# Modulation columns 2048 to 4095: from tile-packed matmuls to row sums on VectorE

## The chip, the cores and the metric

The kernel runs on one core of one Trainium2 chip, in fp32. The metric is the device time of one execution in microseconds (us); less is better. Inputs, weights and output are in HBM, and everything is loaded within the timed execution.

## What is computed

Two transformer blocks on 256 tokens of width 1024. The first is a hybrid layer: a NSA attention with eight heads and a MoBA attention with eight heads, each gated, merged, projected by `w_o`, normalised and added to x. The second is a block conditioned by a vector c. What matters here is its modulation:

```
mod   = silu(c)     @ w_mod + b_mod          # w_mod: 1024 x 6144
mod_c = silu(c_ctx) @ w_mod + b_mod
sh_a, sc_a, g_a, sh_f, sc_f, g_f = split(mod, 6)      # 1024 columns each
csh_a, csc_a, ...               = split(mod_c, 6)
h  = rmsnorm(x, norm_attn)   * (1 + sc_a)  + sh_a
hc = rmsnorm(ctx, norm_attn) * (1 + csc_a) + csh_a
mix = window attention + latent (MLA) attention of h over hc and h, projected by w_out
x  = x + g_a * mix
h2 = rmsnorm(x, norm_ffn) * (1 + sc_f) + sh_f
x  = x + g_f * moe(h2)      # 16 experts, each takes its top 32 tokens; 96 MB of expert weights
return rmsnorm(x, norm_final)
```

Of `mod_c` only the first 2048 columns are used. `g_a` (columns 2048 to 3071) is needed where the attention output is added to x. `sh_f` (columns 3072 to 4095) is needed by the router and by the experts' inputs.

## The kernel before

Every engine has its instruction stream written out by hand, and they meet only at semaphores. The order of the first 300 us is one list, `DENSE` (line 101), of product groups: a name such as `wa10` is one group of matmuls (or of transposes) that fills one PSUM bank, and its consumers on VectorE and ScalarE. `schedule()` turns the list into steps, and PE, VectorE and ScalarE each walk through the same steps in that order (lines 1592 on PE, 2211 on VectorE, 903 on ScalarE), doing what is theirs and waiting where a semaphore says so. Groups not named in `ROUTER` take banks 0 and 1 in turn, so each of them waits until the one two before it has been copied out.

**Loads.** SyncE (SP) issues the weights in the order of `STREAM` (line 63), slots of 128 x 4096 floats (2 MB), into buffers given by `buffer_of` (line 80): for most of the dense part the two halves of `ring`, called buffers 0 and 1, and `qk`, buffer 4. A slot is issued when the last user of its buffer is done (`released`, line 624), and SP waits in order: whatever stands behind a waiting load waits as well.

**Splitting.** For the large products each slot is split into a high and a low half in a shorter float format, in quarters: ScalarE copies the high part of a quarter (`copy`, line 861), VectorE subtracts it (line 2218), and PE multiplies three pairs of parts (line 1242). A quarter may be overwritten only when PE has used the old one, so the splits of the next slot run beside the last group of the slot before it.

**Modulation before.** `w_mod` columns 0 to 4095 come as eight slots M0 to M7, 2 MB each. `mod_slot` (line 1546, its matmul on line 1557) multiplies each with a 32-column operand that holds silu(c) and silu(c_ctx), four column tiles at a time, into bank 2. `MOD_AFTER` says after which group a slot stands in PE's order: M4 after `cO1`, M5 after `gA11`, M6 after `wa10`, M7 after `wa11`. M0 to M3 are one sum (columns 0 to 2047), M4 to M7 another. At `KEPT_AFTER` VectorE adds the bias and keeps it in `mod` (line 2238), and PE turns it to columns in `modT0` and `modT1` (VectorE copies those on line 2410). The rows of g_a also go from `mod` to a row in HBM (line 805) and come back as `gG`, spread over 128 partitions (line 810).

**Columns 4096 to 6143 before, and now.** These are already made in another way, as 16 turned pieces: piece k is 128 x 1024, w_mod's 128 columns as rows, and VectorE multiplies it with the row of silu(c), kept on all partitions in `csil_row`, and sums (`vector_mod`, line 2197, its instruction on line 2202). Their places are in `VEC_AFTER`, and SP loads them (line 823) into four places, with `VEC_LOADS` saying behind which slot.

**The end.** After the dense part come the window attention, the latent attention (32 units on PE, VectorE, ScalarE and GpSimd), the output product, the router and the experts. The expert slots go to buffers that become free; one of them, D0.3, has a buffer of its own, `spare`, and is issued behind KU0 (line 811). `early_slots` (line 699) issues the experts' loads that need places of the attention.

```
EXPERT_CYCLE = [0, 1, 4, 5, 6, 7, 2, 3, 8]
MOD_AFTER = {"qb1": 0, "cT": 1, "za0": 2, "za1": 3, "cO1": 4, "gA11": 5, "wa10": 6, "wa11": 7}
KEPT_AFTER = {"za1": 0, "wa11": 1}
```

## Time and profile before

| | |
|---|---|
| median of 3 runs | 631.47 us (630.45 to 632.05) |
| the profiled execution: its own time | 630.43 us |
| the profiled execution: its span, first to last instruction | 628.6 us |
| PE matmul busy | 567.9 us, 90% |
| VectorE busy | 298.8 us, 48% |
| ScalarE busy | 213.9 us, 34% |
| moved by DMA | 193.36 MB, mean 308 GB/s |
| mean granted TensorE clock | 0.978 of full speed |

Times in the rows are us from the span's start. "PE L1242 MATMUL bank<-a,b" is an operation of line 1242 that writes the tile `bank`. A bracket such as [0.40 <-DVE tabs L2393] says that the engine sat idle for 0.40 us before it and what released it. In the chain of waits each piece is what the next one waited for, or the instruction before it on its engine. In the timeline of an engine, neighbours of one kind are merged (x4). L numbers are lines of the kernel before. With PE a busy time of nearly the whole stretch only says that its instructions followed one another, since they are pipelined.

### The profile page before, as it was taken

To read this page: it belongs to the slowest core of one execution; us is meant where nothing else is said; L and a number is where in the kernel's file an instruction comes from. 1 tells how busy PE (TensorE), PEld (TensorE's weight loads), DVE (VectorE), ACT (ScalarE), POOL (GpSimd) and SP (SyncE) were. 2 spreads that over 40 slices of the span, in tenths; PEclk is the share of its full clock that TensorE was granted. 3 is DMA by queue.
4 is the path that set the end of the run, shared out by engine and by line. 5 is a ranking of instruction groups with operands and counts; after the bars stand their busy time and mean duration, and the time that the engine had idled before them with its cause. 6 is when DMAs were issued, how large, how long until landed. Compare 5 with 4: busy or idle time off the path is not lost.

```text
span 628.6 us, 8827 instructions
## 1 busy us (share of the span) xinstructions
PE 567.9 (90%) x3510; PEld 373.1 (59%) x3510; DVE 298.8 (48%) x701; ACT 213.9 (34%) x453; POOL 37.2 (6%) x66
## 2 busy tenths in 40 slices
PE   8999999999999999999998999999989875665685
PEld 7988977787867887769774444446353511311232
DVE  2656477765668978664747767126211100100002
ACT  2345444644523622664436755022120100100002
POOL 2000000000000000010003433000000000000000
PEclk9999999999999999999999999999999997879988
DMA  8984973859779977915766533668999999999994
GB/s 356 315 292 153 397 285 134 300 221 398 287 273 431 362 258 273 375 61 227 283 268 270 232 101 135 232 248 331 391 432 383 430 431 427 424 427 430 422 421 187
DMA packets 23325, 193.36 MB, mean 308 GB/s; under 512 B 4211, under 2 KB 5619, under 8 KB 11509
## 3 DMA queue, kind: packets, MB, share of 16 engines
q1 hardware_dynamic: 21732, 190.11, 76.1%
q10 hardware_dynamic: 1552, 2.69, 1.2%
q8 instruction: 28, 0.46, 0.3%
q14 instruction: 13, 0.10, 0.0%
HBM read 191.21 MB, written 1.06 MB: 306 GB/s over the span
## 4 chain that ended last, share of the span: by engine, by line
PE 64%; DMA 21%; DVE 6%; ACT 3%; SPq 2%; issue 2%; POOL 1%; ACTq 0%; POOLq 0%; DVEq 0%
PE bank L1242 26%; DMA lat<-in_stream 7%; PE bank L1219 6%; DMA x_sb<-in_stream 5%; PE bank L1906 5%; PE bank L1230 5%; DMA tz<-in_stream 5%; DMA ring<-in_stream 3%; PE bank L1842 2%; PE bank L1288 2%; PE bank L1770 2%; SPq L835 2%; PE bank L1705 2%; PE bank L1557 2%; PE bank L1828 2%
## 5 line engine op out<-in xcount | busy, mean ns | idle before, releaser
L1242 PE MATMUL bank<-weight_parts,u_parts 128*128 128x512 f32 (+1 forms) x384 | 116.6, 386 | 0.8 <-DVE weight_parts L2218 0.4
L1242 PEld LDWEIGHTS bank<-weight_parts,u_parts 128*128 128x128 f32 x384 | 69.9, 188 | 17.1 <-issue 1.8
L2218 DVE TENSOR_TENSOR weight_parts<-ring,weight_parts 128x1024 fp32r<-128x1024 f32 x56 | 66.5, 1222 | 24.0 <-ACT weight_parts L861 21.9
L861 ACT ACTIVATE weight_parts<-ring 128x1024 fp32r<-128x1024 f32 x56 | 57.2, 1055 | 14.4 <-PE bank L1242 14.3
L1242 PE MATMUL bank<-weight_parts,x_parts 128*128 128x512 f32 (+1 forms) x128 | 48.3, 378 | 0.0
L1242 PE MATMUL bank<-u_parts,weight_parts 128*128 128x256 f32 x192 | 36.5, 286 | 1.1 <-DVE weight_parts L2218 1.0
L1201 POOL TENSOR_TENSOR small<-small 128x1 f32<-128x1 f32 (+1 forms) x14 | 8.5, 606 | 487.1 <-DVE small L2021 230.9
L923 ACT ACTIVATE sp<-sp,small 128x128 f32<-128x128 f32 (+1 forms) x48 | 21.3, 444 | 32.0 <-DVE small L2127 32.0
L1242 PEld LDWEIGHTS bank<-u_parts,weight_parts 128*128 128x128 f32 x192 | 30.4, 191 | 2.6 <-issue 1.4
L1149 ACT ACTIVATE sp<-bank 128x512 f32<-128x512 f32 x4 | 2.4, 597 | 73.0 <-PE bank L1906 73.0
L1242 PE MATMUL bank<-x_parts,weight_parts 128*128 128x256 f32 x96 | 27.1, 283 | 0.0
L1242 PEld LDWEIGHTS bank<-weight_parts,x_parts 128*128 128x128 f32 x128 | 24.0, 188 | 4.6
L1906 PE MATMUL bank<-ring,tz 128*32 128x512 f32 x122 | 18.8, 714 | 8.7 <-DMA ring<-in_stream 8.5
L2623 DVE SCALAR_TENSOR_TENSOR sp<-sp,bank 128x512 f32<-128x512 f32 x4 | 2.7, 686 | 50.2 <-ACT sp L1149 50.2
L2625 DVE TENSOR_TENSOR sp<-sp,bank 128x512 f32<-128x512 f32 x4 | 2.8, 688 | 45.6 <-PE bank L1906 45.6
L1219 PE MATMUL bank<-ident,sp 128*128 128x128 f32 x152 | 22.2, 283 | 1.2 <-DVE sp L2190 1.2
L861 ACT ACTIVATE mo<-bank 128x512 f32<-128x512 f32 (+3 forms) x20 | 10.7, 543 | 31.4 <-PE bank L1242 16.9
L1906 PE MATMUL bank<-parts,tz 128*32 128x512 f32 x112 | 15.4, 680 | 6.3 <-DMA parts<-in_stream 6.3
L1219 PEld LDWEIGHTS bank<-ident,sp 128*128 128x128 f32 x152 | 16.8, 143 | 6.7 <-issue 2.8
L1828 PEld LDWEIGHTS bank<-modr,rows 128*128 128x128 f32 x128 | 15.0, 191 | 7.9 <-issue 6.9
L2122 DVE CUSTOM_DVE_ANT_0 sp<-bank,tabs 128x128 f32<-128x128 f32 (+1 forms) x48 | 14.3, 354 | 9.6 <-PE bank L1618 9.4
L1242 PEld LDWEIGHTS bank<-x_parts,weight_parts 128*128 128x128 f32 x96 | 18.4, 191 | 0.0
(368 smaller groups left out, 1058.7 us busy)
## 6 DMA issues: line engine op xcount, KB each, us to landing
ring<-in_stream SPq DMA_DIRECT2D x35, 2048.0 KB, 9.1
qk<-in_stream SPq DMA_DIRECT2D x9, 2048.0 KB, 13.0
parts<-in_stream SPq DMA_DIRECT2D x9, 2048.0 KB, 19.9
tabs<-in_stream SPq DMA_DIRECT2D x6, 2048.0 KB, 16.8
mo<-in_stream SPq DMA_DIRECT2D x5, 2048.0 KB, 27.2
vvc<-in_stream SPq DMA_DIRECT2D x4, 2048.0 KB, 23.2
vvc<-in_vecs SPq DMA_DIRECT2D x12, 512.0 KB, 8.3
parts<-in_stream SPq DMA_DIRECT2D x6, 1024.0 KB, 34.7
```

What stands on the lines that cost most here:

```text
L835: eng.dma_start(slot_columns(name, a, b), stream[n, :, a:b]).then_inc(last_in[h][i], 16)
L861: ins = act.activation(dst, src, ACT.Copy, scale=scale)
L923: ins = act.activation(k, k, ACT.Exp, bias=nm[:, u % 2, 2 * b + q:2 * b + q + 1], accum_out=sums[:, u, 2 * b + q:2 * b + q + 1])
L1219: return pe_.transpose(dst, src, ident[0:n, 0:n])
L1230: ins = pe_.matmul(o, lhs(c), rhs(c), start=(c == 0), stop=(c == chunks - 1))
L1242: ins = pe_.matmul(o, lhs(a, c, i), rhs(b, c, i), start=(c == 0 and n == 0), stop=(c == chunks - 1 and n == 2))
L1288: ins = pe_.matmul(D_(name)[:, S * i:S * i + S], w[:, c, col:col + P], u32[:, c, :], start=(c == 0 and i == 0), stop=(c == KC - 1 and i == 1))
L1557: ins = pe_.matmul(MB[32 * j:32 * j + 32, :], csil[:, c, :], w[:, k, 512 * j:512 * j + 512], start=(c == 0), stop=(c == KC - 1), tile_posi ...
L1828: ins = pe_.matmul(o[:, i * P:(i + 1) * P], rn[:, t, c * P:(c + 1) * P], oh[:, t, g * P:(g + 1) * P], start=(t == 0), stop=(t == TOK - 1))
L1906: ins = pe_.matmul(bank[b][32 * e:32 * e + 32, :], xs[:, c, e * CAP:(e + 1) * CAP], w[e][k], start=(c == 0), stop=(c == KC - 1), tile_posi ...
L2122: ins = dve.tensor_tensor_reduce(spn[:, u % 2, b, P * q:P * q + w], src, table[:, h, P * q:P * q + w], 1.0, -3e38, ALU.add, ALU.max, mx[:, ...
L2218: dve.tensor_tensor(quarter(low, name, q), quarter(slot(name), name, q), quarter(high, name, q).bitcast(F32), ALU.subtract).then_inc(split ...
```

## The change

- M4 to M7, their 64 matmul instructions, their bias sum, the group `modT1` and `KEPT_AFTER["wa11"]` go. w_mod's columns 2048 to 4095 now come as 16 turned pieces of 512 KB, numbered 0 to 15: 0 to 7 are sh_f, 8 to 15 are g_a. Each is one multiply-and-sum on VectorE (`early_vector_mod`), at the places of `EARLY_VEC_AFTER`, behind the dense work of that name.
- The pieces are loaded from ScalarE's queue, at the places of `EARLY_VEC_LOADS`, into two halves of the unused part of `spare`: load n waits until piece n-2 has been summed.
- Without M4 to M7 the stream has four slots less, and the slots after W8 change buffers.
- D0.3, which needs all of `spare`, moves from behind KU0 into `early_slots`, and `gG` with it.
- g_a is now a column (8 values for each partition). It goes to HBM from there, behind the issue of OUT1.
- ScalarE issues the window mask at `xa11`, not at `xa01`; the router's shift sums wait for `shift_known`.
- One bias load of 256 KB goes; the small load `vec_bias` grows from 8 to 16 KB.

```diff
-STREAM = (["W0", "W1", "W2", "W3", "W4", "M0", "WC", "W5", "M1", "W6", "M2", "W7", "M3", "W8", "M4", "W9", "M5",
-           "WA", "M6", "W10", "M7", "W11", "WB", "C0", "WO0", "C1", "WO1", "X2", "KU0",
+STREAM = (["W0", "W1", "W2", "W3", "W4", "M0", "WC", "W5", "M1", "W6", "M2", "W7", "M3", "W8", "W9",
+           "WA", "W10", "W11", "WB", "C0", "WO0", "C1", "WO1", "X2", "KU0",
            "X1", "X0", "QU", "KU1", "OUT0", "OUT1"]
...
-LATE = {"C0": 0, "WO0": 4, "C1": 1, "WO1": 0, "KU0": 1, "X2": 4, "X1": 1, "X0": 0, "QU": 1, "KU1": 0, "OUT0": 2, "OUT1": 3}
+LATE = {"W10": 4, "W11": 1, "WB": 0, "C0": 4, "WO0": 1, "C1": 4, "WO1": 0, "KU0": 1, "X2": 4, "X1": 1, "X0": 0, "QU": 1, "KU1": 0, "OUT0": 2, "OUT1": 3}
...
-MOD_AFTER = {"qb1": 0, "cT": 1, "za0": 2, "za1": 3, "cO1": 4, "gA11": 5, "wa10": 6, "wa11": 7}
+MOD_AFTER = {"qb1": 0, "cT": 1, "za0": 2, "za1": 3}
-KEPT_AFTER = {"za1": 0, "wa11": 1}
+KEPT_AFTER = {"za1": 0}
...
-VEC_LOADS = {"W9": [0, 1], "M7": [2, 3], "W11": [4, 5], "WO0": [6, 7, 8, 9], "C1": [10, 11], "WO1": [12, 13, 14, 15]}
+EARLY_VEC_AFTER = {"cS": [0], "cP": [1, 2], "cO1": [3, 4], "gA10": [5], "modT0": [6], "wa00": [7], "wa10": [8], "gB00": [9],
+                   "ck0": [10], "cc1": [11, 12], "ckv10": [13], "xa12": [14, 15]}
+EARLY_VEC_LOADS = {"kb1": [0, 1], "za0": [2], "zb0": [3, 4], "gA00": [5, 6], "gA01": [7], "modT0": [8], "wa00": [9],
+                   "wa10": [10], "gB00": [11], "ck1": [12], "wo10": [13, 14], "ckv11": [15]}
+VEC_LOADS = {"W9": [0, 1], "W10": [2, 3], "W11": [4, 5], "WO0": [6, 7, 8, 9], "C1": [10, 11], "WO1": [12, 13, 14, 15]}
...
+        early_vec_at = [view(spare, 2048, 1024), view(spare, 3072, 1024)]
...
                 load_piece("D0.2", 1)
+                load_piece("D0.3", 0)
+                eng.wait_ge(gate_row_out, 16)
+                eng.wait_ge(vec_used, N_VEC)
+                eng.dma_start(gG, gate_row.to_broadcast([P, D])).then_inc(gate_row_in, 16)
...
-                if name == "WO0":
-
-                    eng.wait_ge(mod_kept, 2)
-                    for h in range(2):
-                        eng.dma_start(gate_row[:, 512 * h:512 * h + 512], mod[32 * h:32 * h + 1, :]).then_inc(gate_row_out, 16)
-                if name == "KU0":
-
-                    eng.wait_ge(gate_row_out, 32)
-                    eng.wait_ge(vec_used, 13)
-                    eng.dma_start(gG, gate_row.to_broadcast([P, D])).then_inc(gate_row_in, 16)
-                    load_piece("D0.3", 0)
+                if name == "OUT1":
+
+                    eng.wait_ge(gate_ready, 1)
+                    eng.dma_start(gate_row.rearrange("o (p c) -> p (o c)", p=P), mc[:, 0, 16:24]).then_inc(gate_row_out, 16)
...
+                elif kind == "early vec load":
+                    if n >= 2:
+                        eng.wait_ge(early_vec_used, n - 1)
+                    eng.dma_start(early_vec_at[n % 2], A["early_vecs"][n]).then_inc(early_vec_in[n % 2], 16)
...
-                        if name == "xa01":
-
-                            kept(eng, "modT1")
-                            eng.wait_ge(gate_row_out, 32)
+                        if name == "xa11":
+
+                            eng.wait_ge(early_vec_used, N_EARLY_VEC)
                             eng.wait_ge(vec_used, N_VEC)
                             eng.dma_start(modr[:, 0:1024], A["window_mask"]).then_inc(wmask_in, 16)
...
+            def early_vector_mod(k):
+
+                if k == 0:
+                    eng.wait_ge(cond_row_in, 16)
+                eng.wait_ge(early_vec_in[k % 2], 16 * (k // 2 + 1))
+                a = 24 if k < 8 else 16
+                dve.tensor_tensor_reduce(early_vec_at[k % 2], early_vec_at[k % 2], csil_row, 1.0, 0.0, ALU.mult, ALU.add,
+                                         mc[:, 0, a + k % 8:a + k % 8 + 1]).then_inc(early_vec_used, 1)
+                if k % 8 == 7:
+                    eng.wait_ge(early_vec_used, k + 1)
+                    dve.tensor_tensor(mc[:, 0, a:a + 8], mc[:, 0, a:a + 8], vec_bias[:, a - 16:a - 8], ALU.add)\
+                       .then_inc(shift_known if k == 7 else gate_ready, 1)
```

## Rows read from the trace of the kernel before

**Rows 1.** Busy us in stretches: PE, PEld, DVE, ACT, POOL; then PE clock, DMA share, GB/s

```profile
180.00:200.00 20.00, 19.60 (x104) 13.31 (x104) 14.74 (x25) 5.21 (x6) 0.66 (x1) 1.00 1.01 425
200.00:220.00 20.00, 20.00 (x99) 16.78 (x98) 17.45 (x26) 13.33 (x20) 0.04 (x1) 1.00 0.93 376
...
480.00:520.00 40.00, 32.42 (x264) 13.18 (x256) 4.82 (x9) 3.18 (x7) 0.00 (x0) 1.00 1.00 426
```

**Rows 2.** The chain of waits, 174 to 206 us: start, us, what

```profile
174.61 1.85 PE bank L1557 x16
...
192.90 1.85 PE bank L1557 x16
194.75 11.15 PE bank L1242 x48
```

**Rows 3.** The chain of waits, 136 to 149 us

```profile
136.92 1.07 ACT weight_parts L861
...
142.90 0.70 DVE mo L2388
...
143.65 5.73 PE bank L1242 x24
```

**Rows 4.** The chain of waits, 109 to 120 us

```profile
109.11 8.45 DMA ring<-in_stream
...
117.61 1.93 PE bank L1557 x16
```

**Rows 5.** The instructions that use modr: one piece of 128x1024, min/median/max ns

```profile
L2202 DVE CUSTOM_DVE_ANT_0 vvc<-vvc,modr x12: 1215/1219/1226, 185.6 to 248.0; 128x1024 f32<-128x1024 f32 x12
```

**Rows 6.** VectorE's timeline, 177 to 228 us: start, us, line, operation [idle before]

```profile
177.99 0.18 DVE L2132 RECIPROCAL small<-small 128x4 f32<-128x4 f32 x1 [1.02 <-PE bank L1651]
...
181.23 0.69 DVE L2393 SCALAR_TENSOR_TENSOR tabs<-mo,bank 128x512 f32<-128x512 f32 x1 [0.46 <-DVE small L2416]
...
188.10 0.69 DVE L2157 SCALAR_TENSOR_TENSOR ybl_parts<-bank,yb_parts 128x512 fp32r<-128x512 f32 x1 [1.24 <-ACT yb_parts L861]
...
203.01 5.25 DVE L2218 TENSOR_TENSOR weight_parts<-qk,weight_parts 128x1024 fp32r<-128x1024 f32 x4 [1.52 <-ACT weight_parts L861]
...
227.56 0.69 DVE L2400 SCALAR_TENSOR_TENSOR mo<-mo,bank 128x512 f32<-128x512 f32 x1 [2.14 <-PE bank L1242]
```

**Rows 7.** Line 823, all 16 of its loads of 512 KB

```profile
DMA to landing us min/median/max: 3.6/7.2/14.6
```

**Rows 8.** VectorE's timeline, 256 to 298 us

```profile
256.46 3.85 DVE L2218 TENSOR_TENSOR weight_parts<-ring,weight_parts 128x1024 fp32r<-128x1024 f32 x3
...
263.17 3.83 DVE L2218 TENSOR_TENSOR x_low<-qk,x_high 128x832 fp32r<-128x832 f32 x4
267.63 0.15 DVE L2021 TENSOR_SCALAR small<-small 128x1 f32<-128x1 f32 x1 [0.63 <-ACT sp L872]
...
297.72 0.29 DVE L2066 TENSOR_TENSOR sp<-mo,lat 128x128 f32<-128x128 f32 x1 [4.88 <-ACT mo L861]
```

**Rows 9.** The chain of waits, 276 to 298 us

```profile
276.28 1.24 DVE x_sb L2057
...
277.54 1.37 DVE tz L2044 x4
...
281.89 14.80 PE bank L1242 x72
296.71 0.34 ACTq L1048
```

**Rows 10.** SP's timeline, 336 to 364 us

```profile
336.18 0.44 SPq L697 DMA_DIRECT2D lat<-in_stream  x1
...
363.23 0.80 SPq L697 DMA_DIRECT2D late_slot<-in_stream  x2
```

**Rows 11.** Busy us in a stretch, columns as in Rows 1

```profile
355.00:363.00 8.00, 8.00 (x48) 3.70 (x48) 5.60 (x16) 6.45 (x19) 3.80 (x8) 1.00 0.01 5
```

**Rows 12.** DMA issues: out<-in, queue, count, KB each, median us to landing

```profile
modr<-in_window_mask ACTq DMA_DIRECT2D x1, 512.0 KB, 8.8
```

More of the change, by code:

```diff
@@ L87, in buffer_of @@
         return 5
-    return (n - (n > 2)) % 2 if n < SECOND else LATE.get(STREAM[n], (0, 4, 1)[(n - SECOND) % 3])
+    return (n - (n > 2)) % 2 if n < SECOND else LATE.get(STREAM[n], 0)
 BUFFER = [buffer_of(n) for n in range(len(STREAM))]
@@ L113 @@
         "gx4", "gx5", "gx6", "gx7"]
-ROUTER = {"xT10": 2, "xT11": 3, "rB": 4, "cxT00": 2, "cxT01": 3, "cxT10": 4, "cxT11": 5, "mT01": 2, "modT1": 4, "mT11": 4,
+ROUTER = {"xT10": 2, "xT11": 3, "rB": 4, "cxT00": 2, "cxT01": 3, "cxT10": 4, "cxT11": 5, "mT01": 2, "mT11": 4,
           "hT00": 6, "hT01": 5, "lq0": 2, "lq1": 3, "lk0": 2, "lk1": 3, "afT": 0, "slT": 1,
@@ L181, in schedule @@
             out.append(("vec", k))
+        for k in EARLY_VEC_AFTER.get(name, []):
+            out.append(("early vec", k))
+        for k in EARLY_VEC_LOADS.get(name, []):
+            out.append(("early vec load", k))
         if name in ROUND_AFTER:
@@ L243, in build @@
         rope = lat[:, 1792:2176]
-        small = sb("small", 1216)
+        small = sb("small", 1232)
         spare = sb("spare", SLOT)
@@ L400, in build @@
         csil_row = view(modr, 512, 1024)
-        bias = [view(tabs, 3072, 512), view(lat, 1024, 512)]
+        bias = view(tabs, 3072, 512)
+        early_vec_at = [view(spare, 2048, 1024), view(spare, 3072, 1024)]
         vec_at = [view(vc, 3072, 1024), view(vc, 4096, 1024), view(vv, 0, 1024), view(pt, 0, 1024)]
@@ L450, in build @@
         shift_part = tiny(1)
-        vec_bias = tiny(N_VEC)
+        vec_bias = tiny(N_EARLY_VEC + N_VEC)
         csil_col = tiny(KC)
@@ L502, in build @@
         wmask_in = sem("wmask_in")
-        bias_in = [sem(f"bias_in{i}") for i in range(2)]
+        bias_in = sem("bias_in")
         out_done = sem("out_done")
@@ L524, in build @@
         vec_used = sem("vec_used")
+        early_vec_in = [sem(f"early_vec_in{i}") for i in range(2)]
+        early_vec_used = sem("early_vec_used")
+        gate_ready = sem("gate_ready")
+        shift_known = sem("shift_known")
         cond_row = nc.dram_tensor("cond_row", (1, D), F32, kind="Internal").ap()
@@ L790, in _ @@
                     eng.dma_start(tabs[:, 0:8 * CAUSAL], A["nsa_table"]).then_inc(nsa_table_in, 16)
-                    for i in range(2):
-                        eng.dma_start(bias[i], A["mod_bias"][:, 512 * i:512 * i + 512]).then_inc(bias_in[i], 16)
+                    eng.dma_start(bias, A["mod_bias"][:, 0:512]).then_inc(bias_in, 16)
                 if name == "W5":
@@ L1306, in shift_sums @@
             def shift_sums(name):
-                kept(eng, "modT1")
+                eng.wait_ge(shift_known, 1)
                 eng.wait_ge(const_in, 16 * (len(constants) + 1))
@@ L1550, in mod_slot @@
                     eng.wait_ge(cond_ready, 1)
-                if n % 4 == 0 and n:
-                    eng.wait_ge(mod_kept, n // 4)
                 w = slot(f"M{n}").rearrange("p (k n) -> p k n", k=2)
@@ L2236, in _ @@
                     eng.wait_ge(mod_used, 4 * n + 4)
-                    eng.wait_ge(bias_in[n], 16)
-                    dve.tensor_tensor(mod, MB[:, :], bias[n], ALU.add).then_inc(mod_kept, 1)
+                    eng.wait_ge(bias_in, 16)
+                    dve.tensor_tensor(mod, MB[:, :], bias, ALU.add).then_inc(mod_kept, 1)
                 elif kind == "vec":
                     vector_mod(n)
+                elif kind == "early vec":
+                    early_vector_mod(n)
                 elif kind == "ya":
@@ L2754, in stream_of @@
     wm = chunks(a["w_mod_2"][0])
-    for n in range(8):
+    for n in range(4):
         flat[f"M{n}"] = wm[:, 2 * (n % 4):2 * (n % 4) + 2, 2048 * (n // 4):2048 * (n // 4) + 2048].reshape(P, -1)
```

11 lines of the change are left out of this document (7 added, 4 removed), and 2 rows, old and new, of the table DENSE.

## The prediction

> **What bounds the kernel now.** I read the busy time by stretches first. From 180 to 220 us PE is busy 39.6 of 40 us and DMA moves 376 to 425 GB/s; VectorE is busy 32.2 of 40 [rows 1]. So this stretch goes at PE's pace, with VectorE close behind: 7.8 us of room. In 480 to 520 us the DMA share is 1.00 at 426 GB/s [rows 1]: the experts go at the weights' pace. But an expert load starts when a place comes free, and the first places come free from the attention and the first experts' products. So what the dense part loses or gains arrives at the end in full; no bytes are saved (4 x 2 MB become 16 x 512 KB) that could shorten the last stretch.
>
> The chain of waits came next. After 174 us it runs through line 1557 three times, for M5, M6 and M7 (the first and the last of the three stand here), 1.85 us each, and the next products follow at once [rows 2]. M4 is not in it. There the chain goes from ScalarE's split of W8 to VectorE's copy after cO0 at 142.90 and only then to PE at 143.65 [rows 3]; M4 filled a wait.
>
> **The change, part by part.** Signs are the shift of the chain against before; a minus is a gain. The times are those of the profiled execution: span 628.6, own time 630.43, so 1.8 lie around the span, and its own time is 1.04 under the median of 631.47. I apply the shift to the median.
>
> *M4 goes*: 0. VectorE's copy at 142.90 does not depend on it [rows 3]; PE idles 1.85 us instead. Pieces 0 to 5 stand behind cS, cP, cO1 and gA10, where VectorE has room for them: 0.
>
> *Piece 2's load* is issued by ScalarE behind za0, at about 108 us. M3 is issued at 109.11, takes 8.45 us, and PE takes it up at 117.61 as soon as it lands [rows 4]. 512 KB at 425 GB/s are 1.2 us of all DMA engines. Ends: 0, if the piece goes through before M3's data begin; +1.2, if all of it is ahead of or among them. I take +0.5, since it is issued 1 us before M3. It is passed on: from here to 137 us PE has no gap.
>
> *M5 goes, piece 6 comes.* One piece is 1.22 us [rows 5], 1.15 when it follows another instruction closely. VectorE waited 1.02 us for PE at 177.99 and copied wa00 out at 181.23 [rows 6]; wa10 needs that bank. With M5 gone the wait of 1.02 goes, but not more, as VectorE was busy with a split until then. Then modT0's copies and piece 6 (+1.2) stand before wa00's copy. Sum: +0.2 at wa10, where PE's own sum would give -1.85.
>
> *M6 goes, pieces 7 and 8 come.* VectorE now does wa00's copy, piece 7, ybT0's low part, wa10's copy, old piece 0, new piece 8, ybT1's low part. ScalarE must load piece 9 before its copy of ybT0, and that load waits for piece 7; it must load piece 10 before its copy of ybT1, and that load waits for piece 8. Behind the waiting load stand ybT0's and ybT1's high parts; VectorE waits for those, and wa01 and wa11 for VectorE. Worked through: wa10 ends at 185.2; piece 0 until 187.1; piece 8 until 188.2; ScalarE's issue and high part (0.35 + 0.6) until 189.3; low part 0.7. wa11 starts at 190.0, as it did before. M6's 1.85 us is lost, and so is the old slack of 1.24 us at 188.10 [rows 6].
>
> This holds if piece 8 has landed by 187.1. Its load can be issued only when piece 6 is done, at 181.8. The fastest load of that size took 3.6 us, the median 7.2, the slowest 14.6 [rows 7]. W11 and two pieces, 3 MB, are issued ahead of it from 176 on (SP waits there for the last attention product, which VectorE's row at 177.99 [rows 6] shows). 3.5 MB at 426 GB/s are 8.6 us; with the fixed part of the fastest load (3.6 less 1.2 us of data) it lands at 187.1. So no wait, without any margin. Ends: 0 and, by the row of the window mask (8.8 us, below), +3.5.
>
> *M7 goes*: -1.85 [rows 2]. gB00 starts at 192.9 instead of 194.75: of three slots this one is kept.
>
> *Pieces 9 and 10.* Piece 9 comes behind the context's norm, and ScalarE's load 11 waits for it ahead of the split of W11. VectorE had 1.52 us of room before that split at 203.01 and 2.14 at 227.56 [rows 6]. The split ends 0.85 later than before, the next one (WB) is then done without a gap by 220.9, wb00's copy, pieces 6, 7 and 10 follow, and wb10's copy is at 226.5 instead of 227.56. So of -1.85 there is -1.1 left; the pieces took 0.75. Ends: 0 and +1.8.
>
> *Pieces 11 and 12* stand behind cc1 and ahead of WO1's split, which began at 256.46 [rows 8]. wo01's quarters still come in time, by 0.1 to 0.5 us each. But VectorE's work is one chain from there: WO1's split, clT, X2's split (3.83 us from 263.17), the norm at 267.63, before which it had 0.63 us of room [rows 8]; and ScalarE can copy wo01 only behind its half of X2's split. +1.0, which leaves -0.1. Ends: 0 and +2.3. X2's load, which now waits for cc1 on PE, is issued at 252.8 and lands by about 260: before its split.
>
> *Piece 13* stands behind ckv10. VectorE's chain there has no room at all: x_sb at 276.28, hT00 at 277.54, and so on to PE's xa02 at 281.89 [rows 9]. +1.15; ends +1.1 and +1.3.
>
> *Pieces 14 and 15* fall in VectorE's wait of 4.88 us before 297.72 [rows 8]: 0. The window mask's issue, 0.34 us in the chain at 296.71 [rows 9], leaves the chain: -0.35. modT1's transposes and copies are beside it: 0.
>
> *D0.3 and gG* (2.5 MB, 5.9 us at 425 GB/s) are now issued behind the load at 336.18; the next loads are at 363.23 [rows 10], and from 355 to 363 the DMA share was 0.01 [rows 11]. They fit: 0. The gate row is stored and read back meanwhile. One bias load less near 39 us: 0, at best -0.3.
>
> Sum: +0.5 -0.1 (that is +0.2 -0.35 -1.7 +0.75 +1.0) +1.15 -0.35 = +1.2. By the profiled execution 631.6; against the median **632.7**. PE's 7.4 us of removed matmuls become 1.85 us of gain and the rest idle time.
>
> The load of piece 8 is the place where a rule and a row differ. The window mask, also 512 KB and also from ScalarE's queue, beside two 2 MB slots on SP's, took 8.8 us [rows 12], which is the time in which all that was outstanding goes through. The Trainium skill (DMA: Bandwidth & Descriptors, Queues, rings and completion order) says that each DMA engine takes turns between the queues packet by packet. By that alone, as an estimate, a piece beside SP's queue would get half the engines and land in about 5 us, the forecast would stand, and the slow rival below would have no base; by the row it would be 3.5 us worse.
>
> **The rivals.** *PE's time is kept.* VectorE's 7.8 us of room in 180 to 220 us take the pieces of that stretch (6 to 9: 4.9 us) and PE keeps M5 to M7. For it: the busy sum. Against it: the room is in bits of 0.3 to 2 us [rows 6] and the pieces stand in front of bank copies. -5.55 +0.5 +1.15 -0.35 = -4.25: 627.2. Its own range is 624.5 to 630.
>
> *ScalarE's queue is held up by a late piece* (the slower side). Piece 8 lands 8.8 us after its issue, at 190.6; the copy of ybT1, wa11 and all after it wait. It decides from a landing later than 5.3 us, and each us beyond that costs one. Here +3.5: 636.2. For it: the median of 7.2 us [rows 7] is already beyond the point. Against it: those loads stood behind more bytes.
>
> *D0.3 does not fit*: its load holds up those at 363.23, which the experts want much later. At worst the whole 5.9 us less the 8 us gap, so nothing; with gG late, +1: 633.7.
>
> **How the numbers follow.** Chances: forecast 0.47 (own range 630.5 to 634.8), PE's time kept 0.27, a late piece 0.20, D0.3 0.03, others 0.03. The likeliest gives 632.7. The range takes in most of the faster rival and the late piece at its price: 626.0 to 636.4. About 0.3% (1.9 us) is what a measurement can tell from no change, so the limits are 629.6 and 633.4. The forecast gives 0.30 within, 0.15 above and 0.02 below; the faster rival 0.24 below and 0.03 within; the late piece 0.20 above. With the rest: faster 0.28, the same 0.36, slower 0.36.
>
> **What would show it.** Right: PE idle for about 2 us before gA00; wa10 released by VectorE at about the old time; wa11 at about 190.0; gB00 some 1.3 us earlier than 194.75 (the 0.5 of M3 included); ck1 0.6 earlier; xa02 1.5 to 1.6 later than 281.89; then a constant shift to the end. Wrong: line 1557's time gained in full at ck1 (the first rival); VectorE waiting for a DMA at piece 8 with ScalarE idle ahead of ybT1 (the second); a gap on DMA or SP near 363 us that reaches PE (the third).

## The result, and the profile after

The changed kernel took 634.26 us (median of 14 executions, 632.7 to 640.36), the kernel before on the same chips 630.29 (14 executions): a ratio of 1.008, 95% interval 1.0057 to 1.0102 (the ratios here are worked out from all executions; the two medians alone give 1.006). It is slower by 0.8%, 4 to 5 us. The forecast had +1.2 us. The profiled execution took 637.64 us, one of the longer ones, with a span of 635.7, 7.1 more than before.

To see where the time went I took the start of the same instruction in both traces. The shift at the window attention's last weights, 302.53 us before and 309.55 after, is +7.02, and from there it stays nearly constant to the end (+7.1 in the span). So, as forecast, everything happens in the first 303 us. These are TensorE's waits that are new or longer (PE's timeline: start, us, operation, the idle time before it and what ended it):

```profile
119.91 1.92 PE L1568 MATMUL bank<-ring,small 128*32 128x512 f32 x16 [2.14 <-DMA ring<-in_stream]
...
145.95 0.73 PE L1255 MATMUL bank<-weight_parts,u_parts 128*128 128x512 f32 x2 [2.03 <-DVE mo L2414]
...
185.50 0.74 PE L1255 MATMUL bank<-weight_parts,ya_parts 128*128 128x512 f32 x2 [1.43 <-DVE tabs L2419]
...
193.91 0.74 PE L1255 MATMUL bank<-weight_parts,ya_parts 128*128 128x512 f32 x2 [1.55 <-DVE ybl_parts L2168]
...
264.53 0.70 PE L1255 MATMUL bank<-weight_parts,u_parts 128*128 128x512 f32 x2 [1.76 <-DVE weight_parts L2242]
...
286.88 1.95 PE L1232 MATMUL bank<-ident,rows 128*128 128x128 f32 x8 [2.59 <-DVE rows L2479]
```

In this order they are M3, gA00 (117.61 and 143.65 before [rows 3, 4]), wa10, wa11, wo01 and hT00's turns. All but wo01 were in the forecast as places of a wait or of a delay; of wo01 it said that the split's quarters would come in time. What was not in it at all shows in the stretches behind the second and the last of them (the stretch's length, then the busy us of PE, PEld, DVE, ACT and POOL, TensorE's granted clock, DMA share, GB/s):

```profile
144.00:146.00 2.00, 0.05 (x1) 0.06 (x1) 1.83 (x8) 1.72 (x7) 0.00 (x0) 1.00 0.00 0
146.00:148.00 2.00, 2.00 (x7) 1.62 (x8) 2.00 (x4) 0.00 (x0) 0.00 (x0) 0.75 0.42 35
148.00:150.00 2.00, 2.00 (x7) 1.52 (x6) 1.92 (x3) 0.00 (x0) 0.00 (x0) 0.50 0.82 322
150.00:152.00 2.00, 2.00 (x9) 1.62 (x8) 0.00 (x0) 0.00 (x0) 0.00 (x0) 0.90 1.01 381
...
286.00:288.00 2.00, 1.12 (x6) 1.12 (x7) 1.93 (x3) 0.00 (x0) 0.00 (x0) 0.74 0.78 264
288.00:290.00 2.00, 2.00 (x8) 1.95 (x7) 1.93 (x7) 1.14 (x4) 0.00 (x0) 0.50 1.13 481
290.00:292.00 2.00, 2.00 (x11) 1.97 (x10) 1.25 (x2) 1.00 (x3) 0.00 (x0) 0.91 0.91 387
```

TensorE is idle from 144 to 146 (busy 0.05 of 2 us), and after that its granted clock is 0.50 of full speed, the lower of its two levels (1.2 and 2.4 GHz), for about 3 us; the kernel before had 1.00 in all these stretches. The first fall costs 1.63 us, the second 1.24.

The third part is VectorE, behind cc1 (its timeline):

```profile
254.14 1.23 DVE L2213 CUSTOM_DVE_ANT_0 vvc<-vvc,modr 128x1024 f32<-128x1024 f32 x1 [5.32 <-DMA vvc<-in_vecs]
...
260.87 1.22 DVE L2228 CUSTOM_DVE_ANT_0 spare<-spare,modr 128x1024 f32<-128x1024 f32 x1
...
262.01 1.22 DVE L2228 CUSTOM_DVE_ANT_0 spare<-spare,modr 128x1024 f32<-128x1024 f32 x1
...
263.16 4.63 DVE L2242 TENSOR_TENSOR weight_parts<-ring,weight_parts 128x1024 fp32r<-128x1024 f32 x4
```

One of the *old* pieces is waited for 5.32 us; behind it come three more old pieces, then the new pieces 11 and 12, and WO1's split, which began at 256.46 [rows 8], begins at 263.16.

The shifts add up step by step. "Again" is the profile of the first experiment, the same kernel once more (span 635.0). Each cell is the step's own share: the shift at its end less the shift at its beginning.

| up to the start of (before, after, again) | forecast | after | again |
|---|---|---|---|
| M3 (117.61, 119.91, 118.34): all up to M3's landing | +0.5 | +2.30 | +0.73 |
| gA00 (143.65, 145.95, 144.39): M4 gone | 0 | 0 | +0.01 |
| gA00, 4 us on (147.63, 151.56, 149.97): clock | none | +1.63 | +1.60 |
| wa10 (181.97, 185.50, 183.92): M5 gone, piece 6 | +0.2 | -0.40 | -0.39 |
| wa11 (190.02, 193.91, 192.40): M6 gone, pieces 7, 8 | -0.35 | +0.36 | +0.43 |
| gB00 (194.68, 196.87, 195.37): M7 gone | -1.7 | -1.70 | -1.69 |
| wb00 (218.38, 221.32, 219.83): pieces 9, 10 | +0.75 | +0.75 | +0.76 |
| hT00 begun (274.55, 279.81, 279.21): pieces 11, 12 | +1.0 | +2.32 | +3.21, a clock fall of 1.56 in it |
| hT00's turns (280.69, 286.88, 286.29): piece 13 | +1.15 | +0.93 | +0.94 |
| xa12 (290.09, 297.52, 295.69): clock | none | +1.24 | 0 |
| 302.53, 309.55, 307.73: 14, 15, window mask | -0.35 | -0.41 | -0.40 |
| sum | +1.2 | +7.02 | +5.20 |

The first row is more than M3's landing. At the slot before it, M2, the shift was already +0.23 (107.13, then 107.36) and, in the profile taken again, +0.87 (108.00), mainly because PE had waited longer for M1 (0.85 and 1.54 us, before 0.26). M3's own share is thus +2.07 and, again, -0.14.

The theory to test: the schedule's order loses the time (an old piece's load behind a held queue, pieces in front of what TensorE waits for, ScalarE's loads that wait for a piece) and the holes it leaves let the clock fall. The rival: the work itself costs, 16 pieces of VectorE's time and 8 MB through the DMA engines in another form, wherever they stand.

### The profile page after: what moved, and what is told of

Read it like the earlier page. It is cut to its first block, busy times and chain, and to the rows that moved or that the text cites. A ratio compares the mean times of both kernels' runs of the same rounds, so it can differ in the third digit from the quotient of the medians.

```text
span 635.7 us, 8730 instructions
## 1 busy us (share of the span) xinstructions
PE 565.0 (89%) x3442; PEld 373.6 (59%) x3442; DVE 316.3 (50%) x732; ACT 213.4 (34%) x453; POOL 37.2 (6%) x66
## 4 chain that ended last, share of the span: by engine, by line
PE 30%; DMA 16%; DVE 3%; SPq 3%; ACT 3%; issue 1%; POOL 1%; POOLq 0%; DVEq 0%; ACTq 0%
DMA lat<-in_stream 7%; DMA x_sb<-in_stream 5%; PE bank L1917 5%; PE bank L1255 5%; DMA tz<-in_stream 4%; PE bank L1232 3%; SPq L845 3%; PE bank L1243 2%; PE bank L1853 2%; PE bank L1781 2%; PE bank L1716 2%; PE bank L1839 2%; PE bank L1963 1%; PE bank L1675 1%; PE bank L1680 1%
## 5 line engine op out<-in xcount | busy, mean ns | idle before, releaser
L2242 DVE TENSOR_TENSOR weight_parts<-ring,weight_parts 128x1024 fp32r<-128x1024 f32 x60 | 70.8, 1221 | 24.8 <-ACT weight_parts L871 23.4
L871 ACT ACTIVATE weight_parts<-ring 128x1024 fp32r<-128x1024 f32 x60 | 61.1, 1054 | 16.8 <-PE bank L1255 12.1
L2228 DVE CUSTOM_DVE_ANT_0 spare<-spare,modr 128x1024 f32<-128x1024 f32 x16 | 19.2, 1220 | 0.6 <-DMA spare<-in_early_vecs 0.5
```

The source lines that it names most:

```text
L871: ins = act.activation(dst, src, ACT.Copy, scale=scale)
L2228: dve.tensor_tensor_reduce(early_vec_at[k % 2], early_vec_at[k % 2], csil_row, 1.0, 0.0, ALU.mult, ALU.add, mc[:, 0, a + k % 8:a + k % 8 + ...
L2242: dve.tensor_tensor(quarter(low, name, q), quarter(slot(name), name, q), quarter(high, name, q).bitcast(F32), ALU.subtract).then_inc(split ...
```

## The experiments

### The changed kernel once more

No edit.

> The changed kernel itself, unchanged, to see which of the lost times come back in another execution. Theory 1 (the losses belong to the schedule): the time is again 0.8% (about 4 to 6 us) over the kernel before; in the profile TensorE again finds a hole of about 2 us before gA00 (2.03 us in the profile of after), and its granted clock falls after it (0.50 in the stretch 148:150 against 1.00 before the change), and again after the hole ahead of xa02 (0.50 in 288:290). M3 waits again about 2 us for its slot. Theory 2 (the profiled execution of after was a chance one, 637.6 us against a median of 634.3): one or both of the clock falls are missing, and the time is then 1.2 to 1.6 us lower for each one missing. What tells them apart is the granted clock of these two stretches.

Measured: 635.70 us against 629.89, ratio 1.0089 (1.0055 to 1.0122). The hole before gA00 is there (2.04 us) and the clock falls behind it. The second fall came at another place, behind wo01's wait of 1.82 us, and there was none behind the hole of 2.60 us ahead of hT00:

```profile
144.00:146.00 2.00, 1.61 (x5) 1.33 (x6) 2.00 (x5) 0.16 (x1) 0.00 (x0) 0.74 0.03 2
146.00:148.00 2.00, 2.00 (x7) 1.51 (x6) 2.00 (x5) 0.00 (x0) 0.00 (x0) 0.50 0.96 262
...
264.00:266.00 2.00, 2.00 (x8) 1.55 (x7) 2.00 (x3) 0.00 (x0) 0.00 (x0) 0.60 0.94 401
266.00:268.00 2.00, 2.00 (x7) 1.59 (x6) 2.00 (x6) 1.55 (x2) 0.00 (x0) 0.54 0.99 418
...
288.00:290.00 2.00, 2.00 (x12) 1.99 (x11) 1.93 (x6) 1.55 (x4) 0.00 (x0) 1.00 0.97 414
```

M3 landed in time here; its start is late by what PE had waited for M1:

```profile
81.03 1.92 PE L1568 MATMUL bank<-ring,small 128*32 128x512 f32 x16 [1.54 <-DMA ring<-in_stream]
```

So the waits on VectorE belong to the schedule; which hole the clock falls behind, and M3's landing, differ between executions.

### Sixteen turns in M4's hole, and the same once more

```diff
                 if kind == "dense":
                     dense(n)
+                    if n == "cO1":
+                        eng.wait_ge(mod_kept, 1)
+                        unread(16, MB)
```

> After cO1, where the change took the slot M4 away and left TensorE idle for 2.03 us, TensorE does 16 turns of a matrix that nobody reads (into the bank of the modulation, once it is kept); everything else is as in the changed kernel. Theory 1 (the idle hole is what lets TensorE's clock fall): the granted clock of the stretch behind gA00 stays at 1.00, the 128x512 matmuls there stay at 0.39 us instead of 0.63, gA00 starts as late as in the changed kernel (the hole's end is set by VectorE's mo), and from pv 10 on everything is 1.6 us earlier: 1.6 us under the changed kernel, 0.25%. Theory 2 (the clock falls for a reason of the chip's own, whatever stands in the hole): granted clock 0.5 again at about 148, time unchanged. Theory 3 (what TensorE lost here is only cover for VectorE, so it is caught at wa10 or wa11): clock 1.00, but wa11 starts at the same time as in the changed kernel (193.9), and the end does not move.

> The kernel with the 16 turns alone, once more with more rounds, since its profiled execution (633.4 us) and its other times (637.5 to 640.4) were far apart. Theory 1 (the turns give 1.6 us, the three long times were chance): median 1 to 2 us under that of the changed kernel, 633 to 634.5 us. Theory 2 (the turns cost in most executions): median again 637 to 639 us; the profile then has to show where, if it is of such an execution: a wait or a low clock that neither the changed kernel's nor the first profile of this kernel has.

Measured: the first took 638.15 us (ratio 1.0142, 1.0112 to 1.0173; only 4 executions, 633.41 to 640.38), the second 635.92 (1.0091, 1.0055 to 1.0126). In both profiles the hole is 0.29 us and the clock stays; the first one:

```profile
144.00:146.00 2.00, 2.00 (x10) 1.66 (x9) 2.00 (x5) 0.00 (x0) 0.00 (x0) 1.00 0.83 256
146.00:148.00 2.00, 2.00 (x10) 1.51 (x9) 0.44 (x1) 0.00 (x0) 0.00 (x0) 1.00 1.04 414
...
282.00:284.00 2.00, 2.00 (x10) 1.97 (x9) 1.97 (x7) 0.59 (x2) 0.00 (x0) 0.50 0.94 399
```

Without the hole the 1.6 us are kept as far as wo01. Since the clock did not fall behind every hole, two profiles without a fall do not yet show that the hole is its cause; what supports it is that between 100 and 345 us all twelve falls in the fourteen profiles stand right behind a hole of 1.76 us or more, and none elsewhere. But the clock fell behind hT00's hole in both, and the times did not come down: 1.0091 is no less than the changed kernel's 1.0089, and neither of the two medians expected for the second (633 to 634.5, or 637 to 639) came. A gain from the turns alone is not shown, and why the first version took 637.5 to 640.4 in three of four executions stays open: its profile is of the fourth (633.41).

### Piece 2's load one group later

```diff
-EARLY_VEC_LOADS = {"kb1": [0, 1], "za0": [2], "zb0": [3, 4], "gA00": [5, 6], "gA01": [7], "modT0": [8], "wa00": [9],
+EARLY_VEC_LOADS = {"kb1": [0, 1], "za1": [2], "zb0": [3, 4], "gA00": [5, 6], "gA01": [7], "modT0": [8], "wa00": [9],
```

> Piece 2 of the new ones is loaded behind za1 instead of za0 on ScalarE's queue, so that slot M3's transfer is alone on its way. Theory 1 (piece 2's transfer of 0.5 MB shares the DMA engines with M3's last part, and M3 lands 2.1 us later for it): M3's first matmul starts 2 us earlier than in the changed kernel (117.9 instead of 119.9 us), and gA00 and the end follow by up to 2 us, unless VectorE's mo before gA00 holds them. Theory 2 (M3 is late because of all the bytes issued before it, pieces 0 and 1 among them): M3 starts within 0.5 us of where the changed kernel has it. A later landing of piece 2 itself can hold VectorE before za1's split, which would show as a DMA wait of VectorE there.

Measured: 635.85 us, ratio 1.0087 (1.0062 to 1.0112), as the kernel once more. PE did not wait for M3, but nor did it there, so this run alone can't tell the theories apart. All profiles together say more. In the ten with the loads up to M3 unedited, its start shifted by +2.30, +0.73, +0.25, -1.18, -0.99, -0.72, +0.05, +2.96, +1.84 and -0.54 us: +0.47 in the mean. Only a part of that is M3's landing. Counted from M2's start, M3's own share runs from -0.14 to +2.09, +0.77 in the mean; the rest was there before M2. M3's load took 8.0 to 10.5 us in these ten (8.45 before the change), and PE waited for it in six. In the three profiles where piece 2's load stands behind M3's or is cut to 4 KB (here, the next section's second kernel and the last kernel below) it took 7.8, 8.1 and 7.9 us, and PE never waited. The means, 9.2 and 7.9 us, are apart by the 1.2 us that piece 2's 512 KB take. That agrees with theory 1, but three profiles do not show it: M3 also came in time in four of the ten.

### VectorE's sums on 8 columns; sums and loads on 8 columns

```diff
-dve.tensor_tensor_reduce(early_vec_at[k % 2], early_vec_at[k % 2], csil_row, 1.0, 0.0, ALU.mult, ALU.add,
+dve.tensor_tensor_reduce(early_vec_at[k % 2][:, 0:8], early_vec_at[k % 2][:, 0:8], csil_row[:, 0:8], 1.0, 0.0, ALU.mult, ALU.add,
```

The rest of each sum is left out, so these kernels only measure time. In the second kernel also

```diff
-eng.dma_start(early_vec_at[n % 2], A["early_vecs"][n])
+eng.dma_start(early_vec_at[n % 2][:, 0:8], A["early_vecs"][n][:, 0:8])
```

> The sixteen new pieces on VectorE multiply and sum only 8 of their 1024 columns; all loads stay. The output is thereby without the rest of the sums of the shift and of the gate. This takes away 16 x 1.2 us of VectorE's time and leaves what the loads cost and what the TensorE slots M4 to M7 gave back. Theory 1 (VectorE's in-order pieces cost some 3 to 4 us of the end at wa10, wa11, wo01, hT00 and xa02, the rest of the loss comes from M3's landing and the clock falls): 3.5 to 5 us under the changed kernel, at or slightly below the kernel before (629 to 631 us). Theory 2 (the loads, by contention and by the old pieces being late, make most of the loss): not more than 1.5 us under the changed kernel, and the wait of 5.3 us of VectorE on the old piece's load stays with its 1.8 us at wo01.

> The sixteen new pieces load, multiply and sum only 8 of their 1024 columns, so that both the DMA bytes (8 MB of the 193) and VectorE's time are away; the output is without the rest of the sums of the shift and the gate. The kernel that left out only VectorE's time took 631.7 us (ratio to before 1.001). Theory 1 (the new loads' bytes cost M1's and M3's landing and the old pieces' some tenths each, but VectorE's time made most of the loss): 0.5 to 1.5 us under that one, 630 to 631. Theory 2 (TensorE's lost four slots, 4 x 1.85 us, show once nothing else is in the way): 3 to 5 us under it, 626 to 628. Theory 3: the same as that one within 0.5 us, since loads in those stretches are covered.

Measured: 631.72 us, ratio 1.0011 (0.9985 to 1.0036), and 628.01 us, ratio 0.9964 (0.9948 to 0.998). Beside 1.0089 for the kernel once more, VectorE's time is worth some 0.8% where it stands, as expected, and the bytes another 0.5%, more than the 0.5 to 1.5 us expected. PE's timeline of the first, at wa10, wa01 and wa11:

```profile
182.39 0.74 PE L1255 MATMUL bank<-weight_parts,ya_parts 128*128 128x512 f32 x2 [0.37 <-DVE tabs L2419]
186.19 0.73 PE L1255 MATMUL bank<-weight_parts,ya_parts 128*128 128x512 f32 x2 [0.34 <-DVE tabs L2419]
190.81 0.74 PE L1255 MATMUL bank<-weight_parts,ya_parts 128*128 128x512 f32 x2 [1.60 <-DVE ybl_parts L2168]
```

wa10's wait is down from 1.43 to 0.37, but wa11's is unchanged. Its cause, from ScalarE's and then VectorE's timeline of this kernel:

```profile
181.77 1.02 ACTq L947 DMA_DIRECT2D spare<-in_early_vecs  x2
...
189.43 0.60 ACT L871 ACTIVATE yb_parts<-bank 128x512 fp32r<-128x512 f32 x1 [6.00 <-DVE small L2228]
```

```profile
188.84 0.17 DVE L2228 CUSTOM_DVE_ANT_0 spare<-spare,modr 128x8 f32<-128x8 f32 x1 [1.56 <-DMA spare<-in_early_vecs]
```

Piece 8's load is issued at 181.77 and VectorE takes it up at 188.84, 7.1 us later; ScalarE's next load waits for that piece, and the copy of ybT1 stands behind the load. With the bytes away too, wa11 waits only 0.65. A wait made of one queue behind another survives a faster engine.

Behind cc1 the first of these kernels tells two causes apart. VectorE's timeline, then PE's at wo01:

```profile
249.79 1.23 DVE L2213 CUSTOM_DVE_ANT_0 vvc<-vvc,modr 128x1024 f32<-128x1024 f32 x1 [4.97 <-DMA vvc<-in_vecs]
```

```profile
259.00 0.73 PE L1255 MATMUL bank<-weight_parts,u_parts 128*128 128x512 f32 x2 [0.25 <-ACT rows L871]
```

VectorE still waits 4.97 us for the old piece, but wo01 waits 0.25 us, as before the change, and from wb00 to hT00 the shift changes by -0.03 us, where the changed kernel loses 2.32. So the late old piece alone costs nothing here; the loss needs the 2.3 us of pieces 11 and 12 behind it.

### The order of the later half, first try, without and with the turns

```diff
-                   "ck0": [10], "cc1": [11, 12], "ckv10": [13], "xa12": [14, 15]}
+                   "ck0": [10], "cc1": [11, 12], "hT11": [13], "xa12": [14, 15]}
-                    "wa10": [10], "gB00": [11], "ck1": [12], "wo10": [13, 14], "ckv11": [15]}
+                    "wa10": [10], "gB00": [11], "ck1": [12], "wo10": [13, 14], "hT11": [15]}
-VEC_LOADS = {"W9": [0, 1], "W10": [2, 3], "W11": [4, 5], "WO0": [6, 7, 8, 9], "C1": [10, 11], "WO1": [12, 13, 14, 15]}
+VEC_LOADS = {"W9": [0, 1], "W10": [2, 3], "W11": [4, 5], "WO0": [6, 7, 8, 9], "C1": [10, 11, 12, 13], "WO1": [14, 15]}
```

> Two edits of order alone: all four of the old pieces 10 to 13 are loaded right behind C1's weights (instead of 12 and 13 behind WO1's), and the new pieces 13 and 15 stand behind hT11's work and load instead of ckv10's and ckv11's, so that nothing stands ahead of the scaled rows that hT00 waits for. Theory 1 (VectorE works in order, so a late load and a piece ahead of hT00 push the end): VectorE's wait of 5.0 to 5.6 us for the old piece's load goes down to 1.5 us or less, wo01's wait for the split from 1.8 us to 0.5 or less, and the hole before hT00 from 2.60 to 1.45 us: 1.4 + 1.15, some 2.5 us under the changed kernel, and another 1.2 where TensorE's clock then does not fall after hT00. Theory 2 (what is lost there is given back later, since the loads of the experts are the bound behind 345 us): the profile shows those waits gone, and the time stays within 0.5 us of the changed kernel.

> The two edits of the run before, and the 16 turns on TensorE in the hole that slot M4 left. Theory 1: the 16 turns keep TensorE's clock at 1.00 behind gA00 (they did in the profile of the first kernel that had them) and give another 1.6 us: 1.6 us under the kernel with the two edits alone and about 4 us under the changed kernel, 630 to 631 us, as the kernel before. Theory 2 (from the times of the first kernel with the turns, 638.2 us median although its profiled execution took 633.4): in most executions the turns cost more than the clock gives back, and this kernel takes 1 to 3 us more than the one with the two edits alone.

Measured: 634.62 us, ratio 1.0047 (1.0024 to 1.0071), and with the turns 634.31, ratio 1.0062 (1.004 to 1.0084). Both are over what was expected, and the turns gave nothing beside the first. Piece 13's move did what was expected (hole 1.46 us in both, and no clock fall behind it). The loads' move did not. VectorE's and PE's timelines of the first:

```profile
252.21 1.23 DVE L2213 CUSTOM_DVE_ANT_0 vvc<-vvc,modr 128x1024 f32<-128x1024 f32 x1 [5.59 <-DMA vvc<-in_vecs]
```

```profile
260.06 0.70 PE L1255 MATMUL bank<-weight_parts,u_parts 128*128 128x512 f32 x2 [1.99 <-DVE weight_parts L2242]
```

The wait is as long as ever and the clock fell behind wo01 (0.50 in 262 to 264 us). The reason is in SP's queue. Before the change (SP's timeline):

```profile
220.93 0.33 SPq L697 DMA_DIRECT2D ring<-in_stream  x1
223.89 0.33 SPq L823 DMA_DIRECT2D vvc<-in_vecs  x1
225.03 0.33 SPq L823 DMA_DIRECT2D pt<-in_vecs  x1
232.05 0.33 SPq L697 DMA_DIRECT2D ring<-in_stream  x1
```

C1 went out at 220.93, the old pieces 10 and 11 at 223.89 and 225.03, WO1 at 232.05. With four slots gone from the stream the buffers fall to others: C1 now shares `qk` with C0 and is held until ck1 has used that. In the changed kernel:

```profile
218.92 1.47 SPq L833 DMA_DIRECT2D vvc<-in_vecs  x2
235.05 0.33 SPq L711 DMA_DIRECT2D qk<-in_stream  x1
235.43 0.43 SPq L833 DMA_DIRECT2D vvc<-in_vecs  x1
235.90 0.43 SPq L833 DMA_DIRECT2D pt<-in_vecs  x1
236.38 0.53 SPq L711 DMA_DIRECT2D ring<-in_stream  x1
236.95 10.97 SPq L833 DMA_DIRECT2D vvc<-in_vecs  x3
```

Nothing is issued by SP for 14 us; then C1, WO1 and four pieces go out within 3 us and share the engines. My edit kept the pieces behind C1.

### The order of the later half, second try

```diff
-                   "ck0": [10], "cc1": [11, 12], "ckv10": [13], "xa12": [14, 15]}
+                   "ck0": [10], "cc0": [11, 12], "hT11": [13], "xa12": [14, 15]}
-                    "wa10": [10], "gB00": [11], "ck1": [12], "wo10": [13, 14], "ckv11": [15]}
+                    "wa10": [10], "gB00": [11], "ck1": [12], "wo10": [13, 14], "hT11": [15]}
-VEC_LOADS = {"W9": [0, 1], "W10": [2, 3], "W11": [4, 5], "WO0": [6, 7, 8, 9], "C1": [10, 11], "WO1": [12, 13, 14, 15]}
+VEC_LOADS = {"W9": [0, 1], "W10": [2, 3], "W11": [4, 5], "WO0": [6, 7, 8, 9, 10, 11, 12, 13], "WO1": [14, 15]}
```

> Edits of order in the later half only: the old pieces 10 to 13 are loaded behind WO0's weights (SP is then not held before them by C1, which in the changed kernel waits for ck1 until 233.5 us), and the new pieces 11 and 12 are summed after cc0 instead of cc1, 13 after hT11 instead of ckv10. Theory 1 (SP's in-order queue: C1's wait for ck1 holds the old pieces' loads, and these then meet C1's and WO1's bytes): VectorE's wait of 5.6 us for an old piece's load is gone (under 1.5 us), wo01 waits 0.5 us or less instead of 1.8 to 2.0, and the hole ahead of hT00 is 1.5 instead of 2.6 us: 2.3 + 1.15 us, 3 to 4 us under the changed kernel, 631 to 632 us. Theory 2 (the old piece's load is late because the DMA engines are full, whatever SP does): the wait of about 5.6 us is still there, and with it wo01's. Where the two edits were made with C1's queue place kept, that wait stayed.

Measured: 631.89 us, ratio 1.0032 (1.0008 to 1.0057), 0.6% under the kernel once more (1.0089). The profiled execution is the slowest of its 12 (636.04), since M3 came 2.03 us late and the clock fell behind that, but the steps can be read:

```profile
120.57 3.62 PE L1568 MATMUL bank<-ring,small 128*32 128x512 f32 x16 [2.03 <-DMA ring<-in_stream]
...
263.78 0.73 PE L1255 MATMUL bank<-weight_parts,u_parts 128*128 128x512 f32 x2 [0.25 <-ACT rows L871]
...
284.39 1.09 PE L1232 MATMUL bank<-ident,rows 128*128 128x128 f32 x8 [1.45 <-DVE rows L2479]
```

wo01 waits 0.25 us, as before the change, and hT00 1.45. From wb00 to hT00's turns the shift falls by 0.01 (222.09 less 218.38 is +3.71, 284.39 less 280.69 is +3.70); in the changed kernel it rose by 3.25 (+2.94 to +6.19). VectorE's wait for an old piece is 3.71 us, not under 1.5 as expected, and WO1's split begins at 261.82, 1.6 us later than its old start of 256.46 [rows 8] plus TensorE's shift of 3.78; but wo01 no longer waits for it. The run moves the old loads and the pieces 11 and 12 at once, so it does not say which of the two moves was needed; the kernel with 8 columns suggests that taking the pieces' time from in front of the split is enough.

### The order of the earlier half

```diff
-EARLY_VEC_AFTER = {"cS": [0], "cP": [1, 2], "cO1": [3, 4], "gA10": [5], "modT0": [6], "wa00": [7], "wa10": [8], "gB00": [9],
+EARLY_VEC_AFTER = {"cS": [0], "cP": [1, 2], "cO1": [3, 4], "gA10": [5], "yaT0": [6], "yaT1": [7], "gB00": [8, 9],
-EARLY_VEC_LOADS = {"kb1": [0, 1], "za0": [2], "zb0": [3, 4], "gA00": [5, 6], "gA01": [7], "modT0": [8], "wa00": [9],
-                    "wa10": [10], "gB00": [11], "ck1": [12], "wo10": [13, 14], "ckv11": [15]}
+EARLY_VEC_LOADS = {"kb1": [0, 1], "za0": [2], "zb0": [3, 4], "gA00": [5, 6], "gA10": [7], "yaT1": [8], "gA11": [9],
+                    "cxT11": [10, 11], "ck1": [12], "wo10": [13, 14], "ckv11": [15]}
```

> Edits of order in the earlier half only: piece 6 is summed after yaT0, 7 after yaT1, 8 and 9 after gB00 (instead of modT0, wa00, wa10 and gB00), where VectorE waits for ScalarE or TensorE anyway, and ScalarE's loads stand so that none waits for a piece that is not done (7 at gA10, 8 at yaT1, 9 at gA11, 10 and 11 at cxT11). Theory 1 (the pieces at modT0 and wa00 hold VectorE's and, by the load that waits for them, ScalarE's queue): wa10's wait goes from 1.43 to 0.4 us, wa11's from 1.55 to 0.3 or less, gB00 starts 2 to 3 us earlier in its distance to gA00, and the time is 2 to 2.5 us under the changed kernel. Theory 2 (only VectorE's 1.2 us each count): wa10's wait goes, wa11's stays at about 1.6 as in the kernel whose pieces summed 8 columns.

Measured: 632.19 us, ratio 1.0031 (1.0007 to 1.0054). ScalarE no longer waits for a piece with ybT0's and ybT1's copies behind it. In the changed kernel its timeline has

```profile
184.88 2.08 ACTq L947 DMA_DIRECT2D spare<-in_early_vecs  x2
187.00 0.60 ACT L871 ACTIVATE yb_parts<-bank 128x512 fp32r<-128x512 f32 x1 [6.88 <-DVE small L2228]
192.15 0.33 ACTq L947 DMA_DIRECT2D spare<-in_early_vecs  x1
192.53 0.60 ACT L871 ACTIVATE yb_parts<-bank 128x512 fp32r<-128x512 f32 x1 [4.93 <-DVE small L2228]
```

and here

```profile
182.05 0.60 ACT L871 ACTIVATE yb_parts<-bank 128x512 fp32r<-128x512 f32 x1 [4.00 <-PE bank L1232]
185.79 0.60 ACT L871 ACTIVATE yb_parts<-bank 128x512 fp32r<-128x512 f32 x1 [3.14 <-PE bank L1232]
```

What releases the copies is PE again, not the piece. wa10 waits 0.28 us and wa11 not at all. From 147.63 (149.49 here, +1.86) to gB00 (191.71, -2.97) the shift falls by 4.83 us; in the changed kernel by 1.74. Of M5 to M7, 5.55 us of TensorE, 4.83 are kept.

### Both halves, and with the two smaller edits

The diffs of the two runs before together; in the second kernel the sixteen turns and piece 2's later load as well.

> Both sets of edits together, all sixteen pieces and all their bytes kept. Theory 1 (the change loses by where the pieces and loads stand in the queues, not by their work): the time falls to 628 to 630 us, 1 to 2 us under the kernel before and within 1 to 2 us of the kernel that left the pieces' sums and bytes out (628.0). Theory 2 (the bytes and the sums themselves cost, wherever they stand): the time stays over the kernel before, 632 us or more.

> The version with both sets of edits, and two more: the 16 turns on TensorE in M4's hole, and piece 2 loaded behind za1 instead of za0. Theory 1 (the hole ahead of gA00 lets TensorE's clock fall in some executions, in 4 of the 9 profiles that had it so far at 1.6 us each, and M3 lands up to 2.1 us late in some): both are averages of some 0.7 us, so the time is 0.5 to 1.5 us under that version, 625 to 626 us, or a ratio to the kernel before of 0.993 to 0.994, and the profile has granted clock 1.00 behind gA00 and M3 without a wait. Theory 2 (the turns cost what they give back, as in the two timings of the kernel with the turns alone, which were not under the changed kernel's): ratio 0.995 to 0.997 or more. Less than 1 us is near what these rounds can tell.

Measured: 626.56 us, ratio 0.995 (0.993 to 0.9971), and 625.41 us, ratio 0.9915 (0.9898 to 0.9932). All sixteen pieces with all their bytes and sums are now 0.5% and 0.85% *faster* than the kernel before, and the first is no slower than the kernel with sums and loads on 8 columns (0.9964). The first is also under the 628 to 630 us expected for it. The only waits of PE between 138 and 196 us in the first:

```profile
143.11 0.73 PE L1255 MATMUL bank<-weight_parts,u_parts 128*128 128x512 f32 x2 [2.03 <-DVE mo L2414]
179.90 0.74 PE L1255 MATMUL bank<-weight_parts,ya_parts 128*128 128x512 f32 x2 [0.28 <-DVE tabs L2419]
183.70 0.73 PE L1255 MATMUL bank<-weight_parts,ya_parts 128*128 128x512 f32 x2 [0.34 <-DVE tabs L2419]
```

gB00 starts at 189.29 (-5.39) and the end of the dense part is at 296.36 (-6.17). This decides against the rival as it was put: with all the work kept, the time is under the kernel before, and the order alone is worth some 1.4% (1.0089 to 0.995). It does not show that the work is free: a kernel with this order and 8 columns was not run. What the trace shows is how little is left for it: from M3's start (-0.54) to gB00 (-5.39) 4.85 us of M5 to M7's 5.55 are kept. The two versions ran on different chips and their intervals just touch, so which of the two smaller edits brings the second step, or how much of it is chance, is not settled.

## Why the forecast was right or wrong

**The sign and most steps held.** The forecast put slower and no change level (0.36 each); its likeliest time, 632.7, lies within its own limits of no change (up to 633.4), and measured is slower, by 4 to 5 us, 634.26. That is inside the stated range (626.0 to 636.4), but the upper part of the range was there for a late piece 8, and the time came from other terms: that it fell inside is partly luck. M7's 1.7 us are kept, pieces 9 and 10 cost 0.75, the mask's issue gives 0.4, M4's time becomes a hole, D0.3 and gG fit: all within 0.1 us. (The text gives M7 -1.85 and leaves wa11's start where it was, the sum has -1.7 and -0.35; the total is the same.) M5 and M6 are lost to the bank copies and to ScalarE's waiting loads, as worked out, but the two steps missed in opposite ways: -0.40 for +0.2, and +0.36 for -0.35 with 0.46 us of VectorE's wait for piece 8 in it. That together they are -0.04 and, again, +0.04, for -0.15, is luck in part. Piece 13 cost 0.93 for 1.15.

**What failed is the size, in three terms.** First, "*M4 goes*: 0. PE idles 1.85 us instead". The hole was priced as nothing, and nobody does wait in it. But TensorE's clock fell to 0.50 behind it in 4 of the 9 profiles that had the 2.03 us hole, at 1.6 us each time, and behind other holes that the change made. Over all profiles I count 21 holes of 1.76 to 2.60 us at M3, gA00, wo01 and hT00 with 12 falls, and 13 holes of 1.23 to 1.54 us at wo01 and hT00 with none; nor was there a fall behind the waits of wa10 and wa11 (1.43 to 1.68 us). The kernel before had only one hole of 1.23 up to 303 us, and no fall there. The changed kernel's profiles had two falls each, 2.9 and 3.2 us: that alone is over twice the forecast's sum. The Trainium skill (TensorE: Matmul & The Clock Gate, Part 1: The HAM clock gate) says that the array gets the lower of two rates when it has been idle and that the watch over its activity runs free of the kernel's start; the two levels and the varying place agree with the traces here.

**Second, "pieces 11 and 12": +1.0, measured +2.32 and (without the fall) +1.65.** The forecast had wo01's quarters in time; wo01 waited 1.76 and 1.82 us for them. I worked through VectorE's order behind cc1 but took the old pieces as being there in time. The change moves C1 to another buffer, so that SP holds until ck1; everything behind it in that queue was not followed (only X2's load was). Before the change VectorE had 3.32 us to spare there, and the late old piece takes that up: by itself it costs nothing, as the kernel with 8 columns shows, but then the sums of 11 and 12 push the split in full.

**Third, M3's landing: +0.5, measured +2.07 and, again, -0.14.** The whole first step, +0.5 in the forecast, ran from -1.2 to +3.0. That its mean over ten profiles is +0.47 is luck: M3's own share has a mean of +0.77, above the +0.5 taken and with +2.09 above its end of +1.2, and the rest, PE's waits for M1 among it, had no term. Ends that narrow made the range narrower than it should be.

**The rivals.** *A late piece 8*: its load landed 6.0 us after its issue (184.9 to 190.88), 0.7 beyond the point of 5.3, and VectorE waited 0.46 us for it. So the mechanism was there at about an eighth of that rival's 3.5 us. The row of the window mask [rows 12] had given 8.8; the estimate of about 5 us by the turns between queues (the Trainium skill, DMA: Bandwidth & Descriptors, Queues, rings and completion order) was nearer here. In the kernel whose sums are on 8 columns VectorE took the piece up 7.1 us after its issue, between the two, and waited 1.56 us. *PE's time kept* needed the pieces in VectorE's real gaps; they weren't there, and with them there the time is 626.56 against 629.79 on the same chip, 3.2 us less, where that rival had 4.25. *D0.3 does not fit*: it fits; SP issues it at 343.95, and the loads behind it, at 363.23 before [rows 10], go out at 370.24, 7.01 later, which is the shift reached at 302.53.

Not settled: from 345 us to the end the profiles' spans add 0.1 to 3.3 us to the shift reached by then, in kernels that are the same there, which limits what one profile can say of the total. A part of it is the clock again: in 7 of the 14 profiles, not in the kernel before, it fell to 0.50 for about 3 us somewhere between 421 and 435 us.
